# Memory products behind the last value product, buffers in order of release, and three steps moved at a row normalisation

**Trace summary.** How to read it: one execution, slowest core, us unless ns; L and a number is a source line. 1 busy time by engine, 2 the same in 40 slices (tenths; PEclk the granted TensorE clock), 3 DMA queues, 4 the chain that set the end, 5 groups by cost and what they waited for, 6 DMA issues and landing times.

```text
span 746.6 us, 9513 instructions; the slowest of 8 cores (741.4 to 746.6 us)
## 1 busy us (share of the span) xinstructions
PE 690.4 (92%) x3884; PEld 429.0 (57%) x3884; DVE 335.8 (45%) x655; ACT 230.0 (31%) x410; POOL 175.9 (24%) x87
## 2 busy tenths in 40 slices
PE   1879999999998999999997999999999999899964
PEld 0457667777885667667555555555577567433311
DVE  6675996253787677763235141113220037610000
ACT  3524324333308787740123122111010146401000
POOL 2502631120129991025303122222020000000000
PEclk9999999999999999999999999999999999999999
DMA  8998333111340531049446759588893999999994
GB/s 256 322 289 285 128 115 112 57 56 59 112 112 21 165 114 44 1 159 312 150 170 181 230 170 293 174 283 275 245 326 125 305 298 330 340 321 309 342 322 150
DMA packets 52765, 150.38 MB, mean 201 GB/s; under 512 B 3945, under 2 KB 5481, under 8 KB 52722
## 3 DMA queue, kind: packets, MB, share of 16 engines
q1 hardware_dynamic: 44480, 134.63, 56.1%
q10 hardware_dynamic: 8242, 15.15, 6.6%
HBM read 145.03 MB, written 4.46 MB: 200 GB/s over the span
## 4 chain that ended last, share of the span: by engine, by line
PE 76%; issue 11%; DVE 6%; DMA 3%; ACT 3%; ACTq 1%; SPq 0%; POOLq 0%; POOL 0%; DVEq 0%
PE psum L775 33%; PE psum L1116 10%; PE psum L1016 4%; DMA raw<-in_ada_w 2%; PE psum L843 2%; PE psum L1008 2%; PE psum L1319 2%; PE psum L1059 2%; PE psum L992 2%; PE psum L982 2%; PE psum L1299 2%; PE psum L1346 1%; PE psum L1128 1%; PE psum L1184 1%; PE psum L1336 1%
## 5 line engine op out<-in xcount | busy, mean ns | idle before, releaser
L681 POOL TENSOR_TENSOR rstd<-stat,neg_half 128x1 f32<-128x1 f32 (+5 forms) x17 | 29.3, 1722 | 366.5 <-DVE stat L2060 223.8
L775 PE MATMUL psum<-w_hi,h_hi 128*128 128x512 f32 (+1 forms) x256 | 104.6, 408 | 1.8 <-DVE h_lo L2034 1.8
L775 PE MATMUL psum<-w_hi,h_lo 128*128 128x512 f32 (+1 forms) x256 | 100.0, 391 | 0.0
L775 PE MATMUL psum<-w_lo,h_hi 128*128 128x512 f32 (+1 forms) x256 | 99.9, 390 | 0.0
L670 POOL TENSOR_TENSOR w_lo<-raw,w_hi 128x2048 fp32r<-128x2048 f32 x11 | 51.0, 4643 | 122.6 <-DVE w_hi L1934 122.6
L775 PEld LDWEIGHTS psum<-w_hi,h_hi 128*128 128x128 f32 x256 | 48.1, 188 | 23.7 <-issue 10.9
L775 PEld LDWEIGHTS psum<-w_lo,h_hi 128*128 128x128 f32 x256 | 48.1, 188 | 10.4
L775 PEld LDWEIGHTS psum<-w_hi,h_lo 128*128 128x128 f32 x256 | 48.1, 188 | 10.2 <-issue 1.0
L2005 DVE TENSOR_SCALAR steps<-keys,thr 128x512 bf16<-128x512 f32 x112 | 52.5, 544 | 2.4 <-PE psum L843 2.4
L1116 PE MATMUL psum<-raw,h_own 128*64 128x512 f32 x208 | 49.2, 602 | 0.0
L696 POOL TENSOR_SCALAR steps<-keys,thr 128x512 bf16<-128x512 f32 x16 | 35.4, 2217 | 53.7 <-PE psum L843 46.6
(11 more groups left out here) (469 smaller groups left out, 1268.0 us busy)
## 6 DMA issues: line engine op xcount, KB each, us to landing
raw<-in_w_in SPq DMA_DIRECT2D x43, 1024.0 KB, 9.6
raw<-in_ada_w SPq DMA_DIRECT2D x12, 1024.0 KB, 16.7
raw<-in_w_out SPq DMA_DIRECT2D x7, 1024.0 KB, 7.3
slot_pe<-in_w_in SPq DMA_DIRECT2D x7, 1024.0 KB, 10.8
...
```

Of the source, the lines that this page charges most:

```text
L681: pool.tensor_tensor(rstd[:, a:a + n], stat[:, a:a + n], neg_half[:, 0:n], ALU.pow).then_inc(s("rstd_ready"), 1)
L775: last = pe.matmul(out, lhs, rhs, start=(i == 0 and k == 0 and a == 0), stop=(i == c["halves"] - 1 and k == HK - 1 and a == 2))
```

**Timings so far.**

| | us |
|---|---|
| median of 3 runs (745.25 to 746.79) | 745.92 |
| the profiled execution, device time | 748.42 |
| its slowest core, 5: first to last instruction | 746.6 |
| span of the other cores | 741.4 to 746.1 |
| busy on core 5: PE / DVE / ACT / POOL | 690.4 / 335.8 / 230.0 / 175.9 |

**Reference program.**

```
h = rmsnorm(x, norm_mix_g)
ml_q, ml_k, ml_v, ml_o, ml_i, ml_f, sc_b, sc_c, sc_u, sb_q, sb_k, sb_v, g_ml, g_sc, g_sb = split(h @ w_in)
y_ml = head_rmsnorm(sigmoid(ml_o) * mlstm(ml_q, ml_k, ml_v, i_pre, f_pre))
y_sc = short_conv(sc_b, sc_c, sc_u, conv_w)
y_sb = stick_breaking(sb_q, sb_k, sb_v)          # scores, log-sigmoid, running sums over later keys
merged = (sigmoid(g_ml) * (y_ml @ w_ml_proj) + sigmoid(g_sc) * (y_sc @ w_sc_proj)
          + sigmoid(g_sb) * (y_sb @ w_sb_proj))
x = x + merged @ w_out
x = x + square(relu(rmsnorm(x, norm_mlp_g) @ w_up)) @ w_down
out = rmsnorm(x, norm_final_g)
```

**Modification.** Four things are rearranged; no product is added or left out.

1. The memory products go behind the last value chunk KV[3]. They signal twice, after two tiles and after four, so VectorE takes up the first half earlier (`ml_products` counts one more from there on). gsb.0 and gsb.1 come ahead of KV[3], psc.0 and psc.1 between the banks of its second half, psc.2 behind it, psc.3 behind the memory products. `p_ml` and `p_rs` now lie on w_hi.
2. The table of late buffers is renumbered, so that each enters the list at a later piece, and h_end waits for the fourth memory product too.
3. `sb_scores(1)` goes behind the first two `sums_transposed`.
4. At the row normalisation sbq.2 and sbq.3 go behind the first transposes of `normed_transposes`, whose order changes; `row_squares((2,))` goes ahead of the wait for sbq on ScalarE; the low part of the first key half's weights is made by VectorE (`weights_lo`), not by GpSimd.

```diff
-    p_ml, p_rs = r("p_ml", [P, TT, MLH * OWN]), r("p_rs", [P, TT, MLH * OWN])
-    sp_w_at = r.o
+    p_ml, p_rs = (at(n, [P, TT, MLH * OWN], F32, w_hi_at + 8192 * i) for i, n in enumerate(("p_ml", "p_rs")))
+    sp_w_at = qt_at + 8192
...
-    W_LO = slots("w_lo", w_hi_at + 8192 * SPLIT, piece_at["mlv"], piece_at["mlv"] + 3)
-    H_END = slots("h_end", S1 + 8192 * 2, piece_at["mlv"] + 1, piece_at["pml"])
+    W_LO = slots("w_lo", w_hi_at + 8192 * SPLIT, piece_at["mlv"] + 3, piece_at["pml"] + 2)
+    H_END = slots("h_end", S1 + 8192 * 2, piece_at["psb"], piece_at["psb"] + 1)
...
-                sp.wait_ge(half_done, N_HALVES - (slot in (W_LO[0], H_END[0])))
+                sp.wait_ge(half_done, N_HALVES - (slot == W_LO[0]))
+                if slot in H_END:
+                    sp.wait_ge(s("ml_products"), 4)
...
-        lo_upto(E[-1]["end"] + 1)
         rsqrt(1, 2)
+
+        lo_n[0] += 1
...
+            normed(range(TT - 2), range(HK, KT - 1))
+            for i in (2, 3):
+                own_piece("sbq", i, own, OUT_BANK[0])
+            pe.wait_ge(freed["dve"], last_chunk["free_at"])
+            pe.wait_ge(s("act_by_feature"), 1)
+            normed(range(TT - 2), range(HK))
+            pe.wait_ge(s("diag_ready"), TT)
+            normed((TT - 2,), range(KT - 1))
+            pe.wait_ge(s("act_staged"), 2)
+            normed(range(TT - 1), (KT - 1,))
...
+        beside(25)
+
+        def beside_values(i, j):
+            if (i, j) > (0, 1):
+                beside(24 + 4 * i + j)
+            if i == 1 and j % 2:
+                if j == 1:
+                    pe.wait_ge(s("branch_out"), 1)
+                    pe.wait_ge(s("sigmoids"), 3)
+                own_piece("psc", j // 2, by_conv, SUM[1])
+
+        gemm(KV[3], Hh, Hl, before_bank=beside_values)
+        own_piece("psc", 2, by_conv, SUM[1])
+
+        pe.wait_ge(freed["act"], KV[3]["free_at"])
...
+            if t % 2:
+                last.then_inc(s("ml_products"), 1)
+        own_piece("psc", 3, by_conv, SUM[1])
...
-        row_squares((1,))
+        row_squares((1, 2))
         act.wait_ge(pieces_used, used_after("sbq"))
...
         row_diag(2)
+        dve.wait_ge(lo_ready, E[-1]["end"])
+        weights_lo(E[-1]["end"])
...
-        dve.wait_ge(s("ml_products"), 3)
         for i in range(2):
+            dve.wait_ge(s("ml_products"), 3 + i)
```

More of the change, by code:

```diff
@@ L783, in normed_transposes, with normed @@
         def normed_transposes(last_chunk, done):
-            for tiles, features in ((range(TT - 2), ORDER[::-1]), ((TT - 2,), ORDER)):
+            def normed(tiles, features):
                 for t in tiles:
-                    pe.wait_ge(s("diag_ready"), t + 2)
-                for half in features:
-                    if H_BANK[half[0]] in last_chunk["banks"]:
-                        pe.wait_ge(freed["dve"], last_chunk["free_at"])
-                    for t in tiles:
-                        for f in half:
-                            if t == 0 and H_BANK[f] == OUT_BANK[0]:
-                                pe.wait_ge(s("act_staged"), 2)
-                            elif t == 0 and H_BANK[f] == OUT_BANK[1]:
-                                pe.wait_ge(s("act_by_feature"), 1)
-                            last = pe.matmul(bank[H_BANK[f]][:, t * P:(t + 1) * P], X[:, t, f * P:(f + 1) * P],
-                                             diag[:, t, :], start=(t == 0), stop=True, skip_group_check=True)
-                            if t == TT - 2:
-                                last.then_inc(done[f // 4], 1)
+                    for f in features:
+                        last = pe.matmul(bank[H_BANK[f]][:, t * P:(t + 1) * P], X[:, t, f * P:(f + 1) * P],
+                                         diag[:, t, :], start=(t == 0), stop=True, skip_group_check=True)
+                        if t == TT - 2:
+                            last.then_inc(done[f // 4], 1)
+            for t in range(TT - 2):
+                pe.wait_ge(s("diag_ready"), t + 2)
+            normed(range(TT - 2), range(HK, KT - 1))
[8 more added lines that the diff above has]
+            normed(range(TT - 1), (KT - 1,))
         pe.wait_ge(inputs_loaded, 16 * N_IN)
@@ L1153, in beside_out1 @@
                     pe.wait_ge(s("act_staged"), 1)
-                for i in (n - 9,) if n < 11 else (2, 3):
-                    own_piece("sbq", i, own, OUT_BANK[0])
+                if n < 11:
+                    own_piece("sbq", n - 9, own, OUT_BANK[0])
                 if n == 10:
@@ L1302, in _ @@
                     n += 1
-        last.then_inc(s("ml_products"), 1)
-        beside(25)
-        pe.wait_ge(s("ml_stages"), 4)
-        gemm(KV[3], Hh, Hl, before_bank=lambda i, j: (i, j) > (0, 1) and beside(24 + 4 * i + j))
-        beside(32)
-        pe.wait_ge(s("branch_out"), 1)
-        pe.wait_ge(s("sigmoids"), 3)
-        for i in range(2):
-            own_piece("psc", i, by_conv, SUM[1])
+            if t % 2:
+                last.then_inc(s("ml_products"), 1)
+        own_piece("psc", 3, by_conv, SUM[1])
         pe.wait_ge(s("ml_stages"), 5)
-        pe.wait_ge(freed["act"], KV[3]["free_at"])
         for p in range(2):
@@ L1361, in sb_values @@
             last.then_inc(s("sb_pv"), 1)
-        pe.wait_ge(s("u_act"), 2)
-        sb_scores(0)
-        pe.wait_ge(s("u_dve"), 2)
-        sb_scores(1)
         def sums_transposed(r):
@@ L1388, in value_piece @@
             last.then_inc(pieces_used, 1)
+        pe.wait_ge(s("u_act"), 2)
+        sb_scores(0)
+        pe.wait_ge(s("u_dve"), 2)
         sums_transposed(0)
@@ L1392, in _ @@
         sums_transposed(1)
-        own_piece("psc", 2, by_conv, SUM[1])
+        sb_scores(1)
         pe.wait_ge(s("uT_dve"), 1)
@@ L1397, in _ @@
         sums_transposed(3)
-        own_piece("psc", 3, by_conv, SUM[1])
         pe.wait_ge(s("sigmoids"), 4)
@@ L1832, in _ @@
         values_out(1)
-        act.wait_ge(s("ml_products"), 4)
+        act.wait_ge(s("ml_products"), 5)
         for a in range(2):
```

56 lines of the change are left out of this document (28 added, 28 removed).

**Predicted.** Two limits bound the kernel: the weights' stream, then TensorE's path. Stream 7.5 us sooner, path 6.7 later against 13.9 of waits, row normalisation 1.6 sooner; slowest core 738.5, 8.1 less, so median 737.8 us, range 734.8 to 742.

**Effect.** The edit saved 1.3% of the run time.

| | before | after |
|---|---|---|
| median of 4 runs, us | 746.36 (745.25 to 746.99) | 736.08 (735.61 to 736.98) |
| profiled execution, us | 748.42 | 736.00 |
| spans of the 8 cores, us | 741.4 to 746.6 | 730.9 to 734.2 |

The ratio is 0.9873 (95% interval 0.9857 to 0.9889): 9.5 us shorter by it, 10.3 us by the medians, against 8.1 forecast. In e1 and e4 to e10 some cores of the profiled execution ran at a lower granted clock (in e5 to e8 every kernel took some 20 us more), so stretches there are read from the undisturbed cores, those whose mean clock was 0.99 or more.

The account below looks back on a forecast made before the run.

Parts of the forecast that it names:

- The two limits: Kernel's end: the weights' stream decides, with 13.9 us of waits; TensorE's own path would end 13.9 us sooner.
- The stream: Weight loads through SP's queue: the last piece lands 7.5 us sooner, at 730.3 on core 5.
- The idle: Gaps in the weight loads over the 48 pieces from mlv.0 on: 14.5 us before, 7 after.
- psc.3 lands at 567.3: Start of the stream count: psc.3's landing on core 5's clock, from which the 48 pieces follow.
- TensorE's path to the value sums: From 545.1 to the value sums: they start at 596.2 against 589.53, 6.7 us later.
- The wait for gsb: Before the last value chunk: gsb.0 and gsb.1, now needed at once, cost 2.0 us of new waits.
- gives nothing back: Behind the value sums: the psc pieces gone from between the transposes return no time, since TensorE waits for VectorE's sp_l.
- The row normalisation: From the last chunk of out1 to h_hi: h_hi starts at 400.85, 1.6 us sooner.
- four issues are 4.0 us of ScalarE's time: At the row normalisation: ScalarE's four DMA issues, 396.85 to 400.85, come before h_hi starts.
- My bound of -2.5: Row normalisation's largest expected gain, 2.5 us, if the DMA issues shrink.
- The colder TensorE: Rival: a 3.4 us wait before the later keys lowers TensorE's clock, costing 1 us at most: 738.8; chance 0.12.
- The slowest core: Span of the slowest of the eight cores: 738.5 us, 8.1 less than before.

Follow-up runs that it names:

- e1: The kernel before with only the row normalisation part of the change (item 4): 0.9956 of before, 3.3 us shorter.
- e4: The changed kernel with the old table of late buffers, TensorE's new order kept: 1.0107 of before, 8.0 us longer.
- e10: The changed kernel with sb_scores(0) between the last two groups of value sums and VectorE splitting unit 0 ahead of two uT copies: 0.9874 of before.
- e5: The kernel before with three of ScalarE's DMA issues ahead of its wait for sbq, vrow behind h_hi: 36.4 us from second add to h_hi.
- e8: The changed kernel with sb_scores(0) between the last two groups of value sums: 76.7 us from value sums to up0 on three of four undisturbed cores.
- e9: The changed kernel with h_end waiting for the value sums' first half: 57.9 to 61.1 us from up0 to the last piece on undisturbed cores.
- e3: The kernel before with only the table of late buffers renumbered, TensorE's order as before: 1.0170 of before, 12.7 us longer.
- e6: The changed kernel with the first key half's weight split back on GpSimd: 740.4 us in the one execution without a disturbed core.
- e7b: The changed kernel with three extra matmuls, results thrown away, ahead of the first later-keys product: 734.48 us in one execution.

**Why the prediction was right, and where not.**

Forecast 737.8 (734.8 to 742.0), measured 736.1. The mechanism was right in its outline. Several of its terms missed, in both directions, and their sum is smaller than the sizes of the misses; that part is luck.

- **The two limits, 13.9 us of waits for weights in the tail.** Right. They are gone, mlv.0 goes out between the value chunk's banks, and e9 shows that the stream would be the limit again if it came a few us later. e3 and e4 show what SP's strict order does to a table that doesn't fit TensorE's order.
- **The stream, "the last piece lands 7.5 us sooner".** It landed 11.0 us sooner on core 7 (724.05 against 735.05), 15.7 on core 5 (722.0 against 737.7) and 13.0 in the mean of the eight, with 9.1 forecast for stream and row normalisation together. Less the 1.5 us of the executions and the 3.8 of the row normalisation, 7.6 are left for the stream. So the term came out, but two of its steps missed and cancelled. The idle (last landing less psc.3's landing less 48 x 3.25) was put at 14.5 and 7; it was 13.7 before on core 5, whose psc.3 landed at 568.04 and not at 567.3, 12.7 in the mean, and 6.7 now (4.7 to 8.0 by core): 6.0 us less, not 7.5. And "psc.3 lands at 567.3" was left where it was, but it lands 1.6 us sooner beyond the common shift: psc.2 and psc.3 take the buffers that gsb.0 and gsb.1 free, and the change pulls these ahead by the 11.46 us of the memory products. The four psc loads go out in 5.21 us from 538.57 on core 7; before, on core 5, they took 15.41 us from 545.15. They land only a little earlier, since the stream is full there. The rate held: 329 GB/s from 640 to 680 on core 7, 3.2 us a piece.
- **TensorE's path to the value sums, +6.7, measured +5.0 to +6.5.** The wait for gsb was 0 to 1.3 us, not 2.0. ScalarE's four copies (2.07 us) left 0.29 us of waiting, VectorE's second half 0.36: less than my 0.4 and 0.6. The two psc pieces cost their 3.6, and "gives nothing back" was nearly right: from the value sums to the later keys it is 28.08 us against 28.96, and to up0 77.7 against 78.2 where the clock stayed up (core 4), so 0.5 came back.
- **The row normalisation, -1.6, measured -3.8 in the mean (-3.9 on core 5).** The mis-sized term is "four issues are 4.0 us of ScalarE's time". In the new place they take 1.8, and they are done before TensorE's transposes. My bound of -2.5 "if the DMA issues shrink" was too narrow: it took no account of both together. e5 measured the cause by itself. The add, 2.73 to 0.69, was right, and e6 shows that the rest of the step hangs on it.
- **The colder TensorE, 0.12 of chance and "1 us at most", was real and larger.** It is 0 on core 4, 0.9 to 1.3 us on four cores and 2.2 us on cores 1, 6 and 7, 1.4 in the mean; e7b takes it away. A second fall, at up0, costs 1.7 us on cores 0 and 3. It was there before too, on cores 1, 4 and 7, and I had not seen that it matters: the waits for weights took it up.
- **The slowest core, 738.5, was 734.2.** I carried core 5's and core 2's late starts over; their 1 to 2 us belong to the execution, not to the core.

Path and stream came out 0.7 to 5.7 us apart, with the path deciding; I had 0.3. In the mean over the cores the row normalisation gave 2.2 us more than forecast, the way to the value sums 1.0 more and the stretch behind them 0.9 less. The tail gave 2.1 less: the mean core had 12.2 us of waits in it and not core 5's 13.9, and the second fall takes 0.4 of them back. That these cancel is chance.
